# Turning the normalised x tiles by transposing transfers instead of TensorE in the projection stage of a decoder layer

## What was changed

The transposes of the x tiles on TensorE are gone. SyncE's queue issues a transposing transfer for each tile when ScalarE has normalised it, from `xns` straight into `hTs`, right behind the load of the x tile two ahead. VectorE multiplies `hTs` by the gain in place. The waits for the buffers of `hTs` move from VectorE to SyncE's queue, and the small loads and stores among the x loads keep about their places.

```diff
-    a_tr, a_vf, a_vs, a_fm = sig("a_tr"), sig("a_vf"), sig("a_vs"), sig("a_fm")
+    a_tr = [sig(f"a_tr{b}") for b in range(2)]
+    a_vf, a_vs, a_fm = sig("a_vf"), sig("a_vs"), sig("a_fm")
...
-        for j in range(2, 6):
-            e.wait_ge(*a_xn.at(j - 2))
-            e.dma_start(out=xts[j % 2], in_=xf_v[j]).then_inc(*ld_x[j % 2].up(j, 16))
...
-        for j in range(6, 32):
-            e.wait_ge(*a_xn.at(j - 2))
-            e.dma_start(out=xts[j % 2], in_=xf_v[j]).then_inc(*ld_x[j % 2].up(j, 16))
-            if j == 8:
+        for j in range(32):
+            stl, tt = j // 4, j % 4
+            e.wait_ge(*a_xn.at(j))
+            if j + 2 < 32:
+                e.dma_start(out=xts[j % 2], in_=xf_v[j + 2]).then_inc(*ld_x[j % 2].up(j + 2, 16))
+            if stl >= 2 and tt == 0:
+                e.wait_ge(*a_fm.at((stl - 2, 16)))
+                e.wait_ge(*st_h[stl % 2].at(stl - 2))
+            e.dma_start_transpose(out=hTs[stl % 2][:, :, tt * 128:(tt + 1) * 128], in_=xns[j % 2]).then_inc(*a_tr[j % 2].up(j, 16))
+            if j == 3:
...
+            if j == 6:
...
         if j >= 2:
-            e.wait_ge(*a_tr.at(j - 2))
+            e.wait_ge(*a_tr[b].at(j - 2))
...
-        def tr_a(j):
-            b = j % 2
-            e.wait_ge(*a_xn.at(j))
-            if j > 1:
-                e.wait_ge(*a_hT.at(j - 2))
-            for d in range(8):
-                i_ = e.transpose(bank(6 + b, BF16)[:, d * 128:(d + 1) * 128], xns[b][:, d * 128:(d + 1) * 128], identb)
-            i_.then_inc(*a_tr.up(j))
...
-        for j in range(3):
-            tr_a(j)
...
-                if tt == 1:
-                    tr_a(j + 2)
...
-                if stl < 7 and n in (4, 7, 11):
-                    tr_a(stl * 4 + 4 + (n - 3) // 4)
...
-            v.wait_ge(*a_tr.at(j))
-            if stl >= 2 and tt == 0:
-                v.wait_ge(*a_fm.at((stl - 2, 16)))
-                v.wait_ge(*st_h[stl % 2].at(stl - 2))
-            pv = bank(6 + j % 2, BF16).rearrange("p (d t) -> p d t", d=8)
-            v.tensor_tensor(hTs[stl % 2][:, :, tt * 128:(tt + 1) * 128], pv, gat_b, ALU.mult).then_inc(*a_hT.up(j))
+            v.wait_ge(*a_tr[j % 2].at(j))
+            ht = hTs[stl % 2][:, :, tt * 128:(tt + 1) * 128]
+            v.tensor_tensor(ht, ht, gat_b, ALU.mult).then_inc(*a_hT.up(j))
```

More of the change, by code:

```diff
@@ L594, in sp @@
         e.dma_start(out=c01, in_=D["c01"][:, :]).then_inc(*ld_gain.up("c01", 16))
-        for j in range(2, 6):
-            e.wait_ge(*a_xn.at(j - 2))
-            e.dma_start(out=xts[j % 2], in_=xf_v[j]).then_inc(*ld_x[j % 2].up(j, 16))
[L598 to L602, removed]
-        for j in range(6, 32):
-            e.wait_ge(*a_xn.at(j - 2))
-            e.dma_start(out=xts[j % 2], in_=xf_v[j]).then_inc(*ld_x[j % 2].up(j, 16))
-            if j == 8:
+        for j in range(32):
[8 more added lines that the diff above has]
+            if j == 3:
+                e.wait_ge(*t_x.at("s"))
+                e.dma_start(out=rows_w, in_=roww[0:8, :]).then_inc(*st_row.up("w", 16))
+                e.dma_start(out=rows_s, in_=rows_[0:8, :]).then_inc(*st_row.up("s", 16))
+                e.wait_ge(*t_row.at())
+                e.dma_start(out=rows_c.ap(), in_=rowc[0:8, :]).then_inc(*st_row.up("c", 16))
+            if j == 6:
                 e.wait_ge(*st_row.at("c"))
```

## The program it belongs to

```python
# x (4, 4096, 1024) float32
h = rms_norm(x, g_attn[l])        # x * rsqrt(mean(x*x) + 1e-6) * g
z = h @ w_in[l]                   # keys, values, queries, gates
...
o_fox = fox_attention(...)
o_nsa = nsa_attention(...)
merged = jax.nn.sigmoid(g_a) * (o_fox @ w_br_fox[l]) + jax.nn.sigmoid(g_b) * (o_nsa @ w_br_nsa[l])
x = x + merged @ w_out[l]
h = rms_norm(x, g_mlp[l])
x = x + jnp.square(jax.nn.relu(h @ w_ff1[l])) @ w_ff2[l]
return rms_norm(x, g_final)
```

## Baseline

| | us |
|---|---|
| time, median of 3 runs | 1738.73 (1735.97 to 1741.97) |
| profiled execution, its own time | 1743.46 |
| its span, slowest core (core 4) | 1741.9 |
| spans of the eight cores | 1729.6 to 1741.9 |
| TensorE busy, weight loads aside | 1561.3 (90%) |
| ScalarE busy | 933.6 (54%) |
| VectorE busy | 737.8 (42%) |

### Profiler output for the unedited kernel

The page is one execution under the profiler, slowest core; times in us unless marked ns, Lnnn a source line. Parts: engine busy times, 40 slices in busy tenths (PEclk is TensorE's granted clock), DMA queues, the critical chain, the costliest instruction groups (busy, mean ns, idle before and its releaser), DMA issues.

```text
span 1741.9 us, 39931 instructions; the slowest of 8 cores (1729.6 to 1741.9 us)
## 1 busy us (share of the span) xinstructions
PE 1561.3 (90%) x14440; PEld 885.2 (51%) x14440; DVE 737.8 (42%) x1616; ACT 933.6 (54%) x1278; POOL 192.3 (11%) x245
## 2 busy tenths in 40 slices
PE   5998999778888888788878788999999999999997
PEld 2565665645554555555555554444444444444443
DVE  2333333256566756655555542232340440440522
ACT  3453444168889999888979893342330330330311
POOL 3000002101111111101010101222100000000000
PEclk9999999878999999998989899999999999999999
DMA  9545234912332332423241458210266366364443
GB/s 183 120 121 128 97 99 78 141 33 47 58 52 52 52 62 40 70 39 64 37 65 32 68 152 240 73 49 25 78 178 207 124 178 204 109 186 165 145 146 121
DMA packets 152050, 179.27 MB, mean 103 GB/s; under 512 B 58929, under 2 KB 119146, under 8 KB 149684
## 3 DMA queue, kind: packets, MB, share of 16 engines
q1 hardware_dynamic: 132244, 129.53, 25.4%
q0 software_dynamic: 19616, 47.17, 16.6%
HBM read 192.05 MB, written 48.53 MB: 138 GB/s over the span
## 4 chain that ended last, share of the span: by engine, by line
PE 66%; ACT 13%; issue 7%; DMA 6%; DVE 5%; SPq 1%; POOL 1%; DVEq 0%; ACTq 0%; POOLq 0%
PE pair L987 64%; ACT arena L907 11%; DMA arena<-wkv 2%; DMA arena<-w1v 1%; DVE arena L1462 1%; DMA arena<-h_own 1%; DMA arena<-xf 1%; PE pair L996 1%; DVE arena L1514 1%; ACT arena L983 1%; ACT arena L977 1%; DMA arena<-pev 1%; PE pair L1203 1%; ACT arena L918 0%; SPq L657 0%
## 5 line engine op out<-in xcount | busy, mean ns | idle before, releaser
L987 PE MATMUL pair<-arena 128*128 128x512 bf16 (+10 forms) x13724 | 1525.3, 273 | 139.2 <-ACT arena L907 66.4
L987 PEld LDWEIGHTS pair<-arena 128*128 128x128 bf16 (+2 forms) x13724 | 840.1, 100 | 794.6 <-issue 256.9
L907 ACT ACTIVATE arena<-pair 128x1024 bf16<-128x1024 f32 x620 | 597.5, 1033 | 82.3 <-PE pair L987 79.0
L939 ACT ACTIVATE arena<-pair 128x512 f32<-128x512 f32 x128 | 76.1, 598 | 314.6 <-PE pair L987 312.9
L1658 DVE SCALAR_TENSOR_TENSOR arena<-pair,arena 128x512 bf16<-128x512 f32 x128 | 88.0, 690 | 116.6 <-ACT arena L939 116.6
L1462 DVE TENSOR_TENSOR arena<-arena 128x528 bf16<-128x528 bf16 x272 | 114.3, 458 | 2.6 <-ACT arena L899 1.9
L1621 DVE TENSOR_TENSOR arena<-pair,arena 128x512 f32<-128x512 f32 x32 | 20.5, 686 | 199.4 <-PE pair L987 199.4
L812 POOL DMA_DIRECT2D wf_bf<-wf x64 | 31.8, 496 | 343.3 <-ACT arena L907 338.0
L1641 DVE TENSOR_TENSOR arena<-pair,arena 128x512 f32<-128x512 f32 x32 | 22.1, 692 | 109.7 <-PE pair L987 109.6
L927 ACT ACTIVATE arena<-pair 128x512 f32<-128x512 f32 x32 | 19.1, 597 | 91.9 <-PE pair L987 91.9
L1477 DVE TENSOR_TENSOR arena<-arena 128x1024 bf16<-128x1024 bf16 x74 | 49.4, 701 | 18.3 <-ACT arena L907 18.3
(11 more groups left out here) (144 smaller groups left out, 756.5 us busy)
## 6 DMA issues: line engine op xcount, KB each, us to landing
arena<-wf_bf SPq DMA_DIRECT2D x256, 128.0 KB, 3.4
arena<-wf_bf SPq DMA_DIRECT2D x128, 256.0 KB, 4.0
arena<-xf SPq DMA_DIRECT2D x32, 512.0 KB, 4.1
wf_bf<-wf POOLq DMA_DIRECT2D x64, 256.0 KB, 4.7
arena<-xo SPq DMA_DIRECT2D x16, 512.0 KB, 4.8
out<-arena SPq DMA_DIRECT2D x15, 512.0 KB, 5.3
h_own<-arena POOLq DMA_DIRECT2D x8, 512.0 KB, 4.7
q_own<-arena POOLq DMA_DIRECT2D x8, 512.0 KB, 3.0
```

Of the source, the lines that this page charges most:

```text
L907: e.activation(Pts[n % 9], scores(u)[:, :], AF.Exp, scale=SCALE).then_inc(*e_ex.up(u))
L939: e.activation(sqr[n % 2], up_bank(stl, ffc)[:, 0:512], AF.Square).then_inc(*g_sq.up(n))
L987: return e.matmul(o, lhsT, rhs, start=first, stop=last, skip_group_check=True)
```

## Measured

New time over old: 1.0372, so slower.

| | before | after |
|---|---|---|
| median, us | 1739.8 (4 runs) | 1803.76 (4 runs; 1801.46 to 1809.38) |
| ratio, 95% interval | | 1.0372 (1.0354 to 1.0389) |
| profiled execution, its own span | 1741.9 | 1800.1 |
| first round ends at, us | 67.3 | 90.0 |
| last round ends at, us | 314.9 | 382.3 |

The account below looks back on a forecast made before the run. TensorE was taken to bound the projection stage. Waits of 7.3 us against 2.9 us won lose 4.4 us a round, about 31 us over seven rounds, the first at nothing: 1768 us predicted, range 1738 to 1828.

Parts of the forecast that it names:

- The first round is bound by its weights, and I put it at nothing: First of the projection stage's eight rounds: bound by its weights, so the change was put at nothing there.
- the sum: Projection rounds: 7.3 us of waits against 2.9 us won, 4.4 us lost a round, about 31 us over seven.
- VectorE, waiting in order for the transfer, would hold up evictions that TensorE needs: Projection rounds: evictions stand behind VectorE's multiplication; a 6 us transfer gives TensorE waits of 4.5 and 2.8 us a round.
- the transposes would give back 2.9 us a round, 20 us in seven rounds: TensorE in the projections: eight matmuls fewer per tile, at best 2.5 to 2.9 us in each of eight rounds, 20 us.
- the transfer would suffer from the load ahead of it in its queue: SyncE's queue: transfer issued directly behind a 512 KB load of x taking 4.1 us; 6 us estimated for the pair.
- The 14.4 us that TensorE waited for ScalarE ahead of its transposes: Projection stage: 14.4 us of waiting ahead of the turning matmuls, most in one wait while the first weights arrive.
- The strongest way to the other side: Transfer lands in about 3 us, not held up; 1.5 us a round waited, about 1729 us; faster by over 0.3%: 0.13.

## Review

### Why the prediction was right in direction and half in size

The main cause of the 64 us is the latency of the transposing transfers, in two separate places of the projection stage, and both were tested. The stage has eight rounds of four tiles of x, 0 to 7. In the first round the transfers run beside the weight loads and hold up the first matmuls: with only its four tiles turned by TensorE again the kernel took 1781.8 us, 22 us less. In the other rounds each transfer stands behind a 512 KB load of x, and VectorE, which waits in order for the transfer, holds up the evictions that TensorE needs: with the transfer issued ahead of that load the kernel took 1760.6 us, 43 us less, of which about 4 us came in the first round. With both it took 1740.2 us, a ratio of 1.0007 to the kernel before.

The forecast was 1768 us, 29 us slower; the kernel was 64 us slower. Step by step:

- "The first round is bound by its weights, and I put it at nothing" was the step that failed most. It took 22.7 us more (90.0 against 67.3). The weights bound this round before the change, when TensorE turned its tiles while they were still coming in. Now the tiles' own transfers share DMA engines that are 99% busy in the first 25 us: one of them took 29.9 us to land, and they come one after another through two buffers. When the loads of the key and query weights were held back, the third tile landed in 5.7 us instead of 19.7.
- The clock was missing from the sum. In the changed kernel TensorE is busy 243.4 us in rounds 1 to 7; with the transfer issued ahead of the load the same matmuls kept it busy 227.6 us. The granted clock from 92 to 300 us was 0.90 to 0.93 in the first and 0.96 to 0.98 in the second, as in the kernel before (0.98). So about 16 us of the loss are TensorE working at the lower clock behind its waits. This is read from the traces: no run changed the clock alone. In round 1 a core that kept 2.4 GHz took 38.3 us; one that fell towards 1.2 GHz behind its waits took 43.6 us, of which 1.7 us are longer waits.
- That VectorE, waiting in order for the transfer, would hold up evictions that TensorE needs was right. The transfers came in 6.1 and 6.3 us after normalising (forecast 6), and TensorE waited 4.6 and 3.2 us for two tiles of one core (forecast 4.5 and 2.8). With VectorE's multiplications placed behind later evictions, and the transfers as they were, the time fell to 1763.6 us. But not every round had both waits in full: over rounds 1 to 7 TensorE's idle time grew by 39 us, where the forecast had 7.3 us in each of seven rounds, 51 us. The last round has no next tiles to prepare and took only 1.5 us more.
- That the transposes would give back 2.9 us a round, 20 us in seven rounds, was too much. With VectorE's multiplications placed later, all matmuls of a round ran in 31.9 us without a wait, against 34.1 us for a round before, 2.2 us, and TensorE's busy time in rounds 1 to 7 fell from 237.2 us to 227.6 us once its clock was back, 10 us.
- That the transfer would suffer from the load ahead of it in its queue was right: without it the median landing fell from 5.2 to 2.9 us.
- The 14.4 us that TensorE waited for ScalarE ahead of its transposes were read wrongly: most of them were taken for one wait while the first weights arrive. The longest of these waits, 7.9 us, is in round 3, beside the broadcasts, and 3.2 us come at the start:

```profile
22.76 1.01 PE L996 MATMUL pair<-arena 128*128 128x128 bf16 x8 [3.24 <-ACT arena L983]
...
173.44 1.01 PE L996 MATMUL pair<-arena 128*128 128x128 bf16 x8 [7.91 <-ACT arena L983]
```

For rounds 1 to 7 the terms are these (medians of the eight cores, so that they add up only to within a microsecond):

| | forecast, us | measured, us |
|---|---|---|
| TensorE's added waits | +51 | +39 |
| its transposes gone | -20 | -10 |
| its lower clock | not in the sum | +16 |
| together | +31 | +45 |

The waits and the transposes alone come to about 29 us, close to the forecast's 31. Part of that is luck: both terms were too large, by 12 and 10 us, and the errors cancel. So they do in the round of 38.3 us, 4.2 us more than before (forecast 4.4): it has waits of 6.1 us and not 7.3.

The strongest way to the other side, a transfer that lands in about 3 us and a kernel of about 1729 us, did come true in its first half once the load stood behind it, but gave no gain. With the first round mended too the kernel took 1740.2 us: an undisturbed round took about 0.6 us less than before, as one wait of 1.5 us is left in it and only 2.2 us are won, and the rounds 3 and 7 took 1.2 and 1.1 us more.

### What to carry to other kernels

Before moving work from a busy engine to a transfer, look at the queue's content ahead of it and at the first stretch of the kernel, where weights fill the DMA engines: the same transfer took 2.9 us, 5.2 us or 29.9 us here. Issue what is waited for ahead of what is merely prefetched; here that exchange of two lines was worth 43 us. And where an engine works in order, price a new latency at the evictions behind it, and leave room for what TensorE's clock may lose behind the new waits: here that was about 16 us beside 39 us of waits.

### What the runs showed of the hardware

- A transposing transfer of 256 KB (bf16, 128x1024, SBUF to SBUF) lands in 2.7 to 3.1 us (medians of the cores) where no load of x is issued right ahead of it, and keeps SyncE's queue 1.2 us at its issue. A plain load of 256 KB in the same queue lands in 4.0 us in the kernel before. So its latency is no worse than that one's. While the weights filled the DMA engines at the start, issues of it kept the queue up to 13 us.
- It seems to occupy the DMA engines longer than a plain transfer of its size. Between 92 and 300 us the hardware queue used 20.1% of the 16 engines before (core 4), for 11.37 MB, and 40.0% after (core 7; 37.0% on core 4), for 15.73 MB, of which 5.2 MB are 20 transposes:

```profile
q1 hardware_dynamic: 8411, 11.37, 20.1%
```

```profile
q1 hardware_dynamic: 24000, 15.73, 40.0%
```

  At the rate of before (272 GB/s) the other 10.5 MB take 38.6 us of the 83.2; the 20 transposes are left with 44.6 us, 2.2 us each, about 118 GB/s. With core 4's share it is 1.9 us each, about 137 GB/s. This is an estimate: it supposes that the loads of x kept the rate of before. The Trainium skill, Advanced Engine Details and Errata, section X-Bar Transpose (TRN2), expects such transfers to be as fast as regular ones, at 350 to 400 GB/s for a core; by this trace that holds for the latency of a single one and not for the estimated rate, so the measurement decides.
- Waits of like length gave different clocks: behind a wait of 2.31 us core 4 stayed at 2.4 GHz, behind one of 2.40 us in the same round core 0 did not (granted clock 1.00 and 0.79 in the stretches of 8 us around them). Core 4 stayed there behind 3.78 us too.
